# Weight loads of four chunks instead of two from chunk 184 on

### Which function is being tuned?

```python
def hybrid_layer(x, ...):
    h = rms_norm(x, norm1_g)
    proj = einsum('bsd,de->bse', h, w_in)
    yc, ya, yg = short_conv(proj), window_attention(proj), gated_delta(proj)
    mix = concatenate([yc, ya, yg], axis=-1)
    x = x + einsum('bse,ed->bsd', mix, w_out)
    h2 = rms_norm(x, norm2_g)
    hid = square(relu(einsum('bsd,df->bsf', h2, w_up)))
    return x + einsum('bsf,fd->bsd', hid, w_down)
```

### Which lines change?

From chunk 184 to chunk 319 four chunks come with one transfer: 2 MB, 16 KB per partition, 34 such loads in place of 68 pairs. Chunks 320 and 321 stay a pair, and 322 to 327 stay single. A quad takes four neighbouring slots, that is, two neighbouring units; only landing and late_landing (32 slots, 8 quads) are used for it. A quad is issued when all of its four slots are free. The weights lie in memory in the order of the loads, four chunks side by side for each partition. The number of loads in flight stays five.

```diff
+FIRST_QUAD = 184

 def loads_of(chunks):
     loads, c = [], 0
     while c < chunks:
         n = 2 if FIRST_PAIR <= c < chunks - LAST_PAIRS else 1
+        if FIRST_QUAD <= c and c + 4 <= chunks - LAST_PAIRS:
+            n = 4
         loads.append(list(range(c, c + n)))
         c += n
     return loads

 def slots_of(chunks, windows):
     slots, prior, opened = [], [], {}
     used, at = [0] * len(windows), [-1] * len(windows)
+    joined = [cs[0] for cs in loads_of(chunks) if len(cs) == 4]
     for c in range(0, chunks, 2):
+        if c - 2 in joined:
+            continue
+        if c in joined:
+
+            u = min(range(0, (RING + LATE) // 2, 2), key=lambda u: max(used[u], used[u + 1]))
+            free = max(used[u], used[u + 1])
+            slots += range(2 * u, 2 * u + 4)
+            prior += 4 * [free]
+            used[u] = used[u + 1] = c + 4
+            continue
         best = None
```

### Where does the old version spend its time?

How to read it: one execution, slowest core, us unless ns; L and a number is a source line. 1 busy time by engine, 2 the same in 40 slices (tenths; PEclk the granted TensorE clock), 3 DMA queues, 4 the chain that set the end, 5 groups by cost and what they waited for, 6 DMA issues and landing times.

```text
span 529.2 us, 6135 instructions; the slowest of 8 cores (525.5 to 529.2 us)
## 1 busy us (share of the span) xinstructions
PE 457.2 (86%) x2473; PEld 225.0 (43%) x2473; DVE 154.1 (29%) x321; ACT 126.5 (24%) x222; POOL 27.0 (5%) x41
## 2 busy tenths in 40 slices
PE   8999999999999997999999998666766676567667
PEld 7788946787443233655333332221222122122122
DVE  3887744655468995021110000000000000000000
ACT  5874564461414313231010010000000000000000
POOL 2000000000591000000000000000000000000000
PEclk9999999999999997999999999999999999999999
DMA  8999999999999999999999999999999999999994
GB/s 218 336 335 330 337 341 331 340 344 327 336 341 329 345 341 347 338 329 334 344 340 342 339 340 340 339 334 339 339 346 334 342 339 343 329 331 334 341 322 158
DMA packets 27131, 174.56 MB, mean 330 GB/s; under 512 B 3024, under 2 KB 3296, under 8 KB 7648
## 3 DMA queue, kind: packets, MB, share of 16 engines
q1 hardware_dynamic: 26784, 172.60, 96.9%
q10 hardware_dynamic: 320, 1.58, 0.9%
HBM read 173.90 MB, written 0.27 MB: 329 GB/s over the span
## 4 chain that ended last, share of the span: by engine, by line
DMA 55%; PE 31%; DVE 10%; ACT 1%; SPq 1%; issue 1%; POOL 1%; DVEq 0%; ACTq 0%
DMA landing<-in_weights 32%; DMA late_landing<-in_weights 12%; PE main L1319 8%; DMA work_landing<-in_weights 6%; PE main L1312 6%; DMA hi_landing<-in_weights 6%; PE main L1313 6%; PE main L1314 6%; PE side L1539 2%; DVE elim L1200 2%; DVE elim L1196 2%; DVE y L1238 2%; DVE q_all L1147 1%; DVE v_all L1147 1%; POOL du L656 1%
## 5 line engine op out<-in xcount | busy, mean ns | idle before, releaser
L1319 PE MATMUL side<-landing,h_late 128*64 128x512 f32 x264 | 62.9, 600 | 24.2 <-DMA landing<-in_weights 24.2
L1048 DVE TENSOR_TENSOR mix<-q_sq_all 128x256 f32<-128x256 f32 x16 | 6.8, 426 | 246.4 <-ACT q_sq_all L862 246.4
L1312 PE MATMUL main<-w_hi,h_both 128*128 128x512 f32 (+1 forms) x160 | 60.6, 379 | 0.8 <-DVE ring L982 0.6
L1314 PE MATMUL main<-w_hi,h_both 128*128 128x512 f32 (+1 forms) x160 | 59.2, 370 | 0.0
L1319 PE MATMUL main<-landing,mix 128*64 128x512 f32 x212 | 50.9, 601 | 9.1 <-DMA landing<-in_weights 9.0
L869 ACT ACTIVATE tok<-side,rstd 128x512 f32<-128x512 f32 x16 | 11.0, 688 | 183.0 <-PE side L1319 183.0
L1313 PE MATMUL main<-ring,h_both 128*128 128x512 f32 (+1 forms) x144 | 52.9, 367 | 0.0
L1319 PEld LDWEIGHTS side<-landing,h_late 128*64 128x64 f32 x264 | 17.3, 136 | 67.8 <-DMA landing<-in_weights 34.6
L1319 PE MATMUL main<-landing,h_late 128*64 128x512 f32 x184 | 45.6, 616 | 0.0
L963 DVE TENSOR_TENSOR ring<-landing,w_hi 128x1024 fp32r<-128x1024 f32 x25 | 30.2, 1221 | 16.1 <-ACT w_hi L671 16.0
L1312 PEld LDWEIGHTS main<-w_hi,h_both 128*128 128x128 f32 x160 | 30.1, 188 | 8.3 <-issue 3.7
(11 more groups left out here) (281 smaller groups left out, 478.6 us busy)
## 6 DMA issues: line engine op xcount, KB each, us to landing
landing<-in_weights SPq DMA_DIRECT2D x89, 1024.0 KB, 15.5
late_landing<-in_weights SPq DMA_DIRECT2D x24, 1024.0 KB, 15.7
work_landing<-in_weights SPq DMA_DIRECT2D x20, 1024.0 KB, 15.6
hi_landing<-in_weights SPq DMA_DIRECT2D x18, 1024.0 KB, 15.6
landing<-in_weights SPq DMA_DIRECT2D x14, 512.0 KB, 10.0
landing<-in_w_kv SPq DMA_DIRECT2D x4, 544.0 KB, 11.5
landing<-in_weights SPq DMA_DIRECT2D x4, 256.0 KB, 5.4
du<-gate_rows ACTq DMA_DIRECT2D x1, 1024.0 KB, 11.9
```

The lines of the kernel that those rows point to most:

```text
L1312: pe.matmul(o, hi, w_h, start=k == 0, stop=False)
L1314: return pe.matmul(o, lo, w_h, start=False, stop=k == KT - 1)
L1319: return pe.matmul(tiles(bank, CT)[rows], left, raw(c)[:, j * CT:(j + 1) * CT], start=first, stop=last)
```

### How long did it take before?

| what | value |
|---|---|
| time, median of three runs | 529.97 us (529.52 to 530.0) |
| the profiled execution's own time | 531.29 us |
| its span (slowest core, core 1) | 529.2 us |
| spans of the eight cores | 525.5 to 529.2 us |
| TensorE matmul busy | 457.2 us (86%) |
| moved by DMA | 174.56 MB, mean 330 GB/s |
| packets | 27131, of them 7648 under 8 KB |
| chain that ended last, by engine | DMA 55%, PE 31%, DVE 10% |

### What did the forecast say?

The prediction took the DMA stream, about 339 GB/s, to bound the kernel where the change acts. Its terms summed 529.97 - 0.5 + 1.0 = 530.5 us; it forecast 530.4 us, 8 times in 10 between 528.4 and 532.2 us.

### What happened to the run time?

New time over old: 1.0077, so slower.

With the change the kernel takes 533.95 us in the median against 529.75 us, 1.0077 times the time before (95% interval 1.0057 to 1.0096): 0.8% slower. One of its four executions took 556.55 us, with mean clocks of 0.81 to 0.85 on cores 4 to 7, and the ratio leaves it out. The profiled execution took 534.07 us, with a span of 532.0 us on its slowest core, core 2. That one took 531.29 us, 1.5 us above the median of its kernel, so the two traces are 2.8 us apart, where the medians are 4.2 us apart.

What follows compares the result with a forecast made beforehand.

Steps and rivals of the forecast that it cites:

- The stream bounds the kernel, and deeper flight brings nothing: Where the change acts, DMA bounds at about 339 GB/s; the queue was never empty, so more bytes in flight gain nothing.
- Larger packets bring 0.5 us: Over the 210 us stream, doubling packets again gains at most 0.5%, 1.0 us; 0.5 us was counted.
- No stall where the transfers of four chunks begin: At the seam, the tightest load, chunk 200, issues at about 304.7 us and needs chunk 173, already done: no stall.
- The four chunks of the last transfer take 3.60 us: At the end, chunks 316 to 319 start at 515.18 us and finish at 518.8 instead of 517.72: about 1.0 us added.
- The strongest way to the other side: Packet cost or bytes in flight limit the stream more: 1.2% faster, 2.5 us less 1.0, 528.5 us; over 0.2% faster 0.26.

Runs made afterwards that it cites:

- The smaller fillings: One extra 128 x 512 matmul after each pair of chunks, one 128 x 256 after each quad with a fold; 1.0029 on the change, 1.0051 on waits by four.
- one filled kernel: Kernel before with 2 MB transfers for chunks 184 to 315, pairs after, and the smaller extra matmuls up to chunk 311; 1.0032 times the kernel before.

### Why was the prediction wrong?

The forecast was 530.4 us (528.4 to 532.2), no clear change with a lean to slower; measured were 533.95 us against 529.75 us, 4.2 us slower.

The main cause of the measured outcome is that TensorE, fed by four chunks at a time, works in longer bursts with longer rests between them (the longest rest of a core from 320 to 500 us was 1.9 to 2.6 us before and is 2.7 to 3.7 us with the change), its granted clock falls, and the work behind the last landing, which nothing hides, starts with four chunks and in part at a lower clock. From the start of the last transfer's chunks to the last group of matmuls the eight cores needed 12.3 us in the mean (12.0 us in a second trace of the change), where 10.2 us were needed before; with only TensorE's waits made by four it was 12.6 us. The slowest core needed 12.98 us from the landing of chunk 319 to its last group of matmuls, where 9.78 us were needed before: 3.2 us more; the other core of its pair needed 14.29 us, 4.5 us more. At full clock it takes 10.68 us, measured on another core of the same execution, and 10.67 us in a kernel that fills the rests with extra matmuls. So 0.9 us are the grouping and 2.3 to 3.6 us the clock on these cores. The traces of the kernels before and after are 2.8 us apart: 3.2 us more behind the landing, 0.2 us more behind the last group, less 0.6 us by which the data landed earlier. The medians are 4.2 us apart; the other 1.4 us lie in no trace. With only TensorE's waits made by four and every transfer left as it was, the clock fell from 0.99 to 0.94 and the kernel became 0.39% slower, its cores 2.7 us in the mean. With only the last quad made, out of 34, it became 0.66% slower: TensorE rested 4.41 us ahead of it, and its four chunks took 6.15 us instead of 3.65.

Point by point:

- The stream bounds the kernel, and deeper flight brings nothing: right for the bound. From 320 to 480 us it moved 340 GB/s after and 338 before, on the slowest cores.
- Larger packets bring 0.5 us: in the two traces the last quad began 1.3 us earlier in the mean of the eight cores (511.54 us) than the last pair before (512.82 us). But the kernel with only the waits by four, and no larger packet, was as much slower in the mean of its cores as the change, 2.7 and 2.6 us. That a gain exists is not shown.
- No stall where the transfers of four chunks begin: right. DMA was busy 1.00 from 300 to 320 us on the slowest core, SyncE waited for TensorE for 0.6 us in all from 290 to 345 us, and less for TensorE over the whole run than before (the largest such item 23.7 instead of 30.7 us).
- The four chunks of the last transfer take 3.60 us, the work behind them runs as before, and so about 1.0 us is added at the end: this is the step that failed, and this term of the sum was 3.2 us on the slowest core. The grouping was well sized, 0.9 us at full clock. But 3.60 us was read from a stretch in which TensorE never rested, and put at the end of a stream of bursts and rests. On the two slowest cores the four chunks took 4.43 and 5.74 us, and the fold and the six chunks behind them were slower as well. The low clock was not due to the rest right ahead of them alone: that was only 0.6 us on the slowest core, whose clock had been at 0.81 or below since 460 us.
- The strongest way to the other side was sought on the side of the stream. That longer bursts and rests can lower the clock was no term and no rival of the prediction. The trace of the kernel before had a case of it: on core 0, behind a rest of 2.58 us, the matmuls of four chunks took 5.35 us and not 3.60.

The Trainium skill, page "TensorE: Matmul & The Clock Gate", section "HAM oscillation — how this bites in real kernels", tells of bursts of matmuls shorter than the wait for the next data, and of each burst behind the wait running cold. The trace of the kernel with only the last quad agrees: behind a burst of 1.94 us and a rest of 4.41 us the clock was 0.59 in the next 7 us. In the change itself the bursts, 3.65 us and more, were longer than the 0.5 to 2.2 us of rest ahead of the last quad, and half of the cores still had a low clock there.

What stays open is how the loss divides on the slowest core. In a second trace of the change, on another chip, the slowest core ran the end at full clock, in 10.68 us, and was last because its data landed last. With all quads made but the last, one core fell to a clock of 0.55 between 510 and 520 us, never waited again, and was the last of the eight at 537.4 us; that kernel's cores were 1.4 us up in the mean over its runs. The change costs 0.6 to 0.8% and the waits by four alone 0.4%, with intervals that touch. The slowest core was 3.6 us above the mean of the eight in the runs of the change, and 2.6 us in those of the kernel before on the same chip. That may be a cost of the 2 MB transfers, a wider scatter of the eight streams. But a kernel without them, in which TensorE waits by four and extra matmuls fill its rests, had 3.3 us against 2.5 us too. The smaller fillings kept the mean clock at 0.99, and that of the change halved its loss, from 0.61 to 0.29%, but with overlapping intervals; with the waits by four alone the filling did not lower the loss (0.51 against 0.39%, on different chips). In both kernels with this filling the end took 10.7 us on the mean core, and their cores were still 1.6 and 1.9 us up in the mean, of which the 0.5 us of the longer end are only a part. That the low clock costs time at the end rests on the durations in the traces, not on these ratios.

### What carries over to other kernels?

Where a DMA stream bounds and TensorE waits for it, the size of one transfer also sets how long TensorE works and rests in one piece, and with it, in this kernel, the clock at which it works when the stream has ended. Price the work behind the last landing for itself, with durations that were taken behind bursts and rests of the same length, and look at all cores, since the clock differs between them. A coarser last transfer can cost twice: its own work begins late (0.9 us here), and it may run at a low clock (2.3 to 3.6 us on the two slowest cores).

### What did the runs show of the hardware that was not expected?

- Besides the slow level there are stretches with a granted clock of 0.81, at which eight matmuls take 2.33 us instead of 1.94 us. It came above all where TensorE alternates between bursts and rests. From 184 to 300 us the clock was 0.97 to 0.99 on all cores at 97% busy, before and after; but in one filled kernel two cores that were busy all the time had 0.92 from 320 to 500 us, at 0.81 up to 390 us and at 1.00 from 400 us on.
- The Trainium skill, page "TensorE: Matmul & The Clock Gate", section "Seeing it yourself", states a limiter at 13/16 of the clock (81.2%) that takes a whole die once three of its cores run dense matmuls. The level agrees. The rest does not here: all eight cores were 97% busy from 184 to 300 us at 0.97 to 0.99, and between 510 and 520 us cores 0, 1, 4 and 5 had 1.00 while 2, 6 and 7 had 0.81 and 3 had 0.71. In steps of 10 us, cores 0 and 1 were at 0.86 or below from 350 to 510 us, 4 and 5 at 0.88 or below from 330 to 500 us, and 2, 3, 6 and 7 at 0.81 or below from 460 us to the end, so from 460 to 480 us all eight were at 0.81 or below. The measurement decides for this kernel: the low level came and went by pairs of cores, not by dies.
